# Keys evicted by two engines, side steps at other places, and weight casts issued later, in an eight-core encoder trunk

### Which function is being tuned?

```python
h = _rms_norm(x, norm_mix[i])
proj = h @ w_in[i]                       # 1024 -> 2560
q, k, v, g, u = jnp.split(proj, ...)
ret = _retention(q, k, v, g, ret_gn_gain[i])     # 4 heads of 128
ssm = _s5(u, ...)                                # 32 groups of 16 channels, 64 states, both directions
x = x + jnp.concatenate([ret, ssm], axis=-1) @ w_out[i]
...
# in _retention, one direction
kv = jnp.einsum('bhncd,bhnce->nbhde', kc * zeta[None, :, None, :, None], vc)
_, r_prev = lax.scan(step, zeros, kv)    # R = decay * R + kv
# in _s5
xr, xi = associative_scan(...)           # a complex scan over the sequence, in float32
```

### What does the change do?

- The keys of slot 1 (half of each head's) are evicted by VectorE with `tensor_scalar`, those of slot 0 still by ScalarE.
- Side steps stand in slots 1 (two), 2 and 3 (one each) of the rounds that hold retention, and in fewer of the late slots; in sequence 2's norm there are two at each tile instead of one or two.
- In the first norm the cast of the u weights is issued behind tile 2, the casts of head 0 behind tiles 9, 11 and 13, and those of heads 1 to 3 behind the norm.
- In sequence 0 all values are evicted by ScalarE, where VectorE did every second tile. Two zero fills of the block-diagonal table go to GpSimd. Three steps of the S5 tables come before the first tile instead of five.
- TensorE's lag-zero group goes from u tile 6 to 8, and the tap groups with it to later places.

```diff
+GATES = {1: 2, 2: 1, 3: 1}
 def scan_ops(s, hh, n):
     if s == 1:
         if hh == 0:
             return 1 if n >= 5 and n % 2 == 1 else 0
-        if hh == 1:
-            return 1 if n in SIDE and n < 18 else 0
-        if hh == 2:
-            return 1 if n in SIDE else 0
-        return (1 if hh == 3 else 2) if n >= 10 else 0
+        if hh < 4:
+            return GATES.get(n, 1 if n >= 16 else 0)
+        return GATES.get(n, 2 if n >= 10 else 0)
     if s == 2:
         if hh == 0:
-            return 1 if n >= 9 and n % 2 == 1 else 0
-        return 1 if hh == 1 and n >= 14 else 0
+            return 1 if n >= 7 and n % 2 == 1 else 0
+        return GATES.get(n, 1 if n in (16, 17) else 0) if hh == 1 else 0
     return 0
 def sum_ops(hh, n):
     if hh == 0:
         return 1 if n >= 12 else 0
-    if hh == 3:
-        return 1 if n >= 14 else 0
-    return 1 if n >= (10 if hh == 4 else 11) else 0
+    return GATES.get(n, 1 if n >= (14, 14, 18, 17)[hh - 1] else 0)
-FAR_U = {7: 0, 8: 1, 9: 2, 10: 3, 12: 4, 13: 5, 15: 6}
-FAR_M = {5: 7}
+FAR_U = {9: 0, 10: 1, 11: 2, 12: 3, 13: 4, 15: 5}
+FAR_M = {4: 6, 6: 7}
...
# pool_program
-            convert_in(gpsimd, cv_u(0), UNIT_U, 2048, 512)
+            for i in range(2):
+                gpsimd.memset(BD[i], 0.0).then_inc(*c_pool("bd", i))
# pool_norm
                 if s == 0:
-                    if 1 <= i < 13:
-                        h, part = divmod(i - 1, 3)
...
+                    if i == 2:
+                        convert_in(gpsimd, cv_u(0), UNIT_U, 2048, 512)
+                    if i in (9, 11, 13):
+                        convert_head(gpsimd, 0, (i - 9) // 2)
             if s == 0:
-                convert_in(gpsimd, cv_v(0), UNIT_V, 1536, 512)
...
+                for h in range(1, 4):
+                    for part in range(3):
+                        convert_head(gpsimd, h, part)
+                convert_in(gpsimd, cv_v(0), UNIT_V, 1536, 512)
                 gpsimd.dma_start(out=wO, in_=w_out_d).then_inc(*cv_o(0))
# act_norm
-                if i >= 3 and i % 2 == 1:
+                if i >= 3 and (s == 0 or i % 2 == 1):
                     t = i - 3
                     scalar.wait_ge(*p_v[s, t])
# act_ret
-            if n < 2:
+            if n == 0:
                 scalar.wait_ge(*p_trk[s, h, n])
# dve_s5_tables
-                    chained(vector, ops.memset(B[other, :, ds], 0.0))
# dve_norm
-                for _ in range(5):
+                for _ in range(3):
                     next(small)
-                if 0 <= i - 2 < 16 and (i - 2) % 2 == 1:
+                if s > 0 and 0 <= i - 2 < 16 and (i - 2) % 2 == 1:
                     vector.wait_ge(*p_v[s, i - 2])
                 if s == 2 and 2 <= i < 16:
-                    scan_next(vector, 2 - i % 2)
+                    scan_next(vector, 2)
# dve_u
-                if s == 1:
-                    scan_next(vector, 1)
# dve_ret
+            if n == 1:
+                vector.wait_ge(*p_trk[s, h, n])
+                if h == 0 and s > 0:
+                    vector.wait_ge(*st_sx[2][s])
+                src = pbb(keys_bank(n)).rearrange("p (j a d) -> p j a d", j=4, a=2)
+                for d, K in enumerate((Kf, Kb)):
+                    for a in range(2):
+                        c = h * 4 + d * 2 + a
+                        vector.tensor_scalar(out=K[:, n * 8 + a:(n + 1) * 8:2, :], in0=src[:, :, a, :], scalar1=ZFB[:, c:c + 1],
+                                             scalar2=None, op0=ALU.mult).then_inc(*v_K(s, h, d, a))
# pe_u
-                if s == 0 and t == 6:
+                if s == 0 and t == 8:
                     pe_lag(tensor)
# pe_ret, ahead of the first state product
-                    tensor.wait_ge(*a_K[s, h, 1, 1, 1])
+                    tensor.wait_ge(*a_K[s, h, 0, 1, 1])
+                    tensor.wait_ge(*v_K[s, h, 1, 1])
```

More of the change, by code:

```diff
@@ L382, in emit @@
         st_tap, st_wide = [sig("st_tap%d" % i, 16) for i in range(2)], sig("st_wide", 16)
-        p_lag, st_lag, l_wvf = sig("p_lag"), sig("st_lag", 16), sig("l_wvf", 16)
+        st_lag, l_wvf = sig("st_lag", 16), sig("l_wvf", 16)
         l_nm, l_xt = sig("l_nm", 16), [sig("l_xt%d" % i, 16) for i in range(NX)]
@@ L394, in emit @@
         p_grp, a_gs, a_qs, v_r, g_rot, g_qf, g_qb = sig("p_grp"), sig("a_gs"), sig("a_qs"), sig("v_r"), sig("g_rot"), sig("g_qf"), sig("g_qb")
-        p_trk, a_K, p_kv, v_R, a_Rbf = sig("p_trk"), sig("a_K"), sig("p_kv"), sig("v_R"), sig("a_Rbf")
+        p_trk, a_K, v_K, p_kv, v_R, a_Rbf = sig("p_trk"), sig("a_K"), sig("v_K"), sig("p_kv"), sig("v_R"), sig("a_Rbf")
         p_sc, v_Sm, p_o, a_sq, p_mean = sig("p_sc"), sig("v_Sm"), sig("p_o"), sig("a_sq"), sig("p_mean")
@@ L766, in convert_in, with convert_head @@
             gpsimd.dma_start(out=wI_unit(off, ncols), in_=w_in_cols(c0, ncols)).then_inc(*done)
+        def convert_head(gpsimd, h, part):
+            if part == 0:
+                convert_in(gpsimd, cv_h[h](0), unit_g(h), 1024 + h * 128, 128)
+            elif part == 1:
+                convert_in(gpsimd, cv_h[h](1), unit_q(1, h), 512 + h * 128, 128)
+            else:
+                convert_in(gpsimd, cv_h[h](2), unit_q(0, h), h * 128, 128)
         def pool_norm(gpsimd, s):
@@ L1390, in dve_far @@
             yield
-            for d, H, other in ((0, H0, H1), (1, H1, H0)):
+            vector.wait_ge(*c_pool["bd", 1])
+            for d, H in ((0, H0), (1, H1)):
                 ds = slice(d * 16, d * 16 + 16)
                 for B, BB in zip(BD, (BBr, BBi)):
-                    chained(vector, ops.memset(B[other, :, ds], 0.0))
-                    chained(vector, ops.tensor_copy(out=B[H, :, ds], in_=BB[H, :, :]))
+                    chained(vector, ops.tensor_copy(out=B[H, :, ds], in_=BB[H, :, :]), *(("bd",) if d and B is BD[1] else ()))
                 yield
@@ L1426, in dve_far @@
                 if q == 0:
-                    vector.wait_ge(*p_lag[0])
+                    vector.wait_ge(*p_tap["lag"])
                     tt(lagst[0:16, :, :].rearrange("p g c -> p (g c)"), pbf(tap_bank(3))[0:16, :], diagD[0:16, :, :].rearrange("p g c -> p (g c)"), ALU.add, "lag0")
@@ L1786, in pe_lag @@
                 inst = tensor.matmul(out, lhsT=BBi[:, g, :], rhs=Cn_[:, g, :], start=False, stop=True)
-            inst.then_inc(*p_lag(0))
+            inst.then_inc(*p_tap("lag"))
         def pe_taps(tensor, q):
             tensor.wait_ge(*c_far["C", q, 1])
+            if q == 0:
+                tensor.wait_ge(*c_dve["bd"])
             for gp in range(2):
@@ L1839, in pe_norm @@
                     if t >= 2:
-                        tensor.wait_ge(*done_by(a_V, v_V, t)[s, t - 2])
+                        tensor.wait_ge(*norm_by(a_V, v_V, s, t - 2))
                     for kt in range(8):
@@ L1855, in transposes @@
                     tensor.wait_ge(*norm_by(a_UJ, v_UJ, s, 7))
-                    tensor.wait_ge(*a_V[s, 14])
-                    tensor.wait_ge(*v_V[s, 15])
+                    tensor.wait_ge(*norm_by(a_V, v_V, s, 14))
+                    tensor.wait_ge(*norm_by(a_V, v_V, s, 15))
                 if m == 4:
```

### What does the profiler show before the change?

One profiled execution on the slowest core, in us unless ns is written; L12 is line 12 of the kernel. 1 busy time (PEld: TensorE's weight loads), 2 busy tenths in 40 slices (PEclk: granted clock), 3 DMA queues, 4 the chain that ended last, 5 costly groups with the idle time before them and its releaser, 6 DMA issues.

```text
span 2646.5 us, 39539 instructions; the slowest of 8 cores (2636.4 to 2646.5 us)
## 1 busy us (share of the span) xinstructions
PE 2380.0 (90%) x12744; PEld 1183.6 (45%) x12744; DVE 1804.9 (68%) x2371; ACT 1270.0 (48%) x1931; POOL 896.4 (34%) x962
## 2 busy tenths in 40 slices
PE   3798769876898699999999999999999999999998
PEld 1444336433554354444444544444444544444443
DVE  7667766777777545886797456976896356745752
ACT  4555554465446655551454355542552545533541
POOL 4207641476236521331232122331331113312330
PEclk9899979998999799999999999999999999999999
DMA  9822046686647384522423774414216765223212
GB/s 207 135 103 68 33 144 163 155 113 97 195 153 99 124 262 172 199 71 89 159 69 136 241 249 157 153 68 163 103 50 215 229 217 183 80 80 112 72 49 96
DMA packets 122375, 361.31 MB, mean 137 GB/s; under 512 B 22640, under 2 KB 52976, under 8 KB 107632
## 3 DMA queue, kind: packets, MB, share of 16 engines
q1 hardware_dynamic: 84336, 333.62, 37.5%
q0 software_dynamic: 37840, 25.17, 8.6%
HBM read 299.53 MB, written 112.71 MB: 156 GB/s over the span
## 4 chain that ended last, share of the span: by engine, by line
PE 74%; DVE 10%; issue 6%; ACT 5%; DMA 4%; POOL 1%; DVEq 0%; SPq 0%; ACTq 0%; POOLq 0%
PE ph L2152 31%; PE ph L2137 17%; PE ph L2102 6%; PE ph L1952 5%; PE ph L1873 3%; PE ph L1842 2%; PE ph L2085 1%; DVE big L1433 1%; DMA big<-x 1%; ACT big L1076 1%; DVE big L1598 1%; DMA big<-wU_s 1%; PE ph L1913 1%; DVE big L1626 1%; DVE big L1617 1%
## 5 line engine op out<-in xcount | busy, mean ns | idle before, releaser
L2152 PE MATMUL ph<-big 128*128 128x512 bf16 x4224 | 919.4, 381 | 15.9 <-DMA big<-wU_s 10.4
L2152 PEld LDWEIGHTS ph<-big 128*128 128x128 bf16 x4224 | 414.2, 98 | 520.0 <-issue 26.7
L2137 PE MATMUL ph<-big 128*128 128x512 bf16 x2112 | 457.0, 379 | 0.2 <-POOL big L884 0.2
L1749 DVE SCALAR_TENSOR_TENSOR big<-ph,big 128x1023 f32<-128x1023 f32 x264 | 338.1, 1281 | 143.2 <-ACT big L1196 85.3
L2137 PEld LDWEIGHTS ph<-big 128*128 128x128 bf16 x2112 | 206.6, 98 | 249.6 <-issue 0.9
L1952 PE MATMUL ph<-big 128*128 128x512 bf16 x1152 | 279.3, 389 | 20.7 <-DVE big L1598 18.3
L875 POOL TENSOR_TENSOR big<-big 128x1023 bf16<-128x1023 f32 x66 | 155.8, 2361 | 338.9 <-ACT big L1171 338.9
L795 POOL TENSOR_SCALAR big<-big 128x1 f32<-128x1 f32 x144 | 53.2, 370 | 624.3 <-ACT big L1178 376.3
L842 POOL TENSOR_TENSOR big<-big 128x512 bf16<-128x512 f32 x96 | 138.8, 1447 | 316.8 <-DVE big L1598 316.6
L1178 ACT ACTIVATE big<-big 128x1024 bf16<-128x1024 f32 x48 | 50.7, 1057 | 351.9 <-DVE big L1732 351.9
L1598 DVE TENSOR_TENSOR big<-ph,big 128x512 f32<-128x512 f32 x192 | 128.5, 683 | 81.8 <-ACT big L1057 66.4
(11 more groups left out here) (181 smaller groups left out, 3364.0 us busy)
## 6 DMA issues: line engine op xcount, KB each, us to landing
big<-wU_s SPq DMA_DIRECT2D x66, 1024.0 KB, 4.9
big<-x SPq DMA_DIRECT2D x96, 512.0 KB, 6.2
x_s<-big SPq DMA_DIRECT2D x48, 512.0 KB, 3.5
big<-x_s SPq DMA_DIRECT2D x48, 512.0 KB, 3.4
y<-big SPq DMA_DIRECT2D x48, 512.0 KB, 2.6
big<-wD_s SPq DMA_DIRECT2D x3, 5632.0 KB, 25.5
big<-s5far_s SPq DMA_DIRECT2D x6, 2048.0 KB, 10.9
big<-sx_s SPq DMA_DIRECT2D x6, 2048.0 KB, 9.9
```

The source lines that it names most:

```text
L1749: vector.scalar_tensor_tensor(out=A_[:, vg, p + 1:p + 1 + n], in0=z[:, 0:n], scalar=cw[:, ch, 0:1], in1=A_[:, vg, p + 1:p + 1 + n], op0=AL ...
L2137: inst = tensor.matmul(pbf(down_bank(i) + hf), lhsT=lhsT, rhs=wdn[:, c, hf * 512:(hf + 1) * 512], start=c == 0, stop=c == NCT - 1)
L2152: inst = tensor.matmul(ph[u % 2 * 2 + vg][:, hf * 512:(hf + 1) * 512], lhsT=wup[n % NWU][:, kt, vg, (c % 2) * 128:(c % 2 + 1) * 128], rhs= ...
```

### What were the times without the change?

| | |
|---|---|
| time, median of 3 runs | 2655.94 us |
| the profiled execution | 2648.06 us, span of its slowest core 2646.5 us |
| PE busy in the span | 2380.0 us, 90% |
| DVE busy | 1804.9 us, 68% |
| ACT busy | 1270.0 us, 48% |
| POOL busy | 896.4 us, 34% |
| first norm | PE products from about 30 to 95 us |
| heads of sequence 0 | about 173 to 380 us |

### Faster or slower?

Run time went up by 0.52%.

| | before | after |
|---|---|---|
| time, median of 11 runs each | 2654.88 us | 2664.89 us |
| ratio, 95% interval | | 1.0052 [1.003, 1.0074] |
| profiled execution, slowest core's span | 2646.5 us | 2663.0 us |
| PE busy | 2380.0 us | 2382.8 us |
| DVE busy | 1804.9 us | 1827.7 us |

What follows compares the result with a forecast made beforehand. It saw TensorE waiting on VectorE's scaling in the first norm and on key evictions and VectorE's last output in the heads. Gains of 10 + 10 = 20 us off 2655.9 gave 2636 us, range 2608 to 2660.

Steps and rivals of the forecast that it cites:

- The first norm gives about 10 us: First normalisation of sequence 0: value weights land 7 to 9 us sooner, VectorE sheds eight casts; about 10 us gained.
- Two kinds of stretch feel the change: Only sequence 0's first normalisation and the head stages of all three sequences feel the change, about 10 us each.
- the moved tap groups: Tap groups that move: they change nothing in what TensorE does, counted as zero.
- Each of twelve heads gains 0.5 to 1.5 us: Heads of all sequences: VectorE's key evictions and side steps moved out of the tail give 10 us in all.
- the other side: Heads: evictions and two side steps delay the state recurrence 2 us a head, 2670 us; no separate chance given.
- VectorE needs 1.4 to 2.8 us for four evictions: Heads, before the state products: four key evictions of 512 elements on VectorE should take 1.4 to 2.8 us.

### Why was the prediction wrong?

I forecast 2636 us, 20 us faster; the kernel took 2664.9 us, 10 us slower by the medians, half a per cent by the ratio. The main cause of the loss is the burst of weight casts that the change issues behind the first norm. Twelve of them go out in 10 us and take 94.6% of the DMA engines' time until 150 us; a 512 KB store of a table, 3.1 us before, took 33.12 us; ScalarE stood 22.8 us and TensorE 16.7 us, and sequence 0's u stage (the projection of u behind the first norm) grew by 20.2 us. With the casts held back until the stage's last table it took 77.4 us, as before the change. The second cause is VectorE's load in sequence 0's heads, 12.5 us: side steps early in the rounds, and the keys.

- *The first norm gives about 10 us: the value weights land sooner, VectorE is relieved, ScalarE can carry eight more evictions.* Right in size: 10.9 us, the weights 6.7 us sooner, where 7 to 9 had been forecast. The reason was narrower than told: with the casts alone put back the first u product came at 100.7 us (98.6 before the change, 87.7 with it), so the relief of VectorE gave nothing that shows.
- *Two kinds of stretch feel the change, the first norm and the heads; the moved tap groups count as zero.* So the u stage was put at nothing, and this is the step that failed. I counted what the casts no longer disturb and not what they disturb at their new place. The moved groups were indeed worth only 1 us beside the burst (97.0 us with them at their old places, against 98.0), but the casts moved into the one stage that stores tables through two buffers, where ScalarE can't go on until a store has landed. Before the change the last casts, of the output and gate weights, were issued at 94 us with little ahead of them and had landed by 123.6 us, 3 us ahead of the first such store at 126.5. With ten casts ahead of them they landed at 152 and 154.5 us, and the store, issued at 119.3, at 152.5.
- *Each of twelve heads gains 0.5 to 1.5 us, 10 us in all.* Wrong for sequence 0: its heads took 12.5 us longer. Right for the other eight taken together, which gained 7.3 us. I had read VectorE busy 33.46 us of 42 in a round and told of that as the other side's argument; it was the main line in sequence 0, where VectorE also builds the summing tables. There two side steps ahead of the state recurrence hold it up, 5.13 us from the evictions' start to the first state against 2.46 with the steps late, the steps themselves take longer in their early slots (65.5 us for the 40 large ones, before 58.3), and the keys add 1.65 us a head. From head 1's first gate product on, the heads of sequence 0 took 150.5 us before and 165.1 as changed; with the steps alone put back they fell by 10.7 us, with the keys alone by 7.2. Each costs more beside the other: alone, against the kernel before, the steps cost 7.4 us and the keys 3.9. With both put back and the casts spread, sequence 0's heads took 180.6 us, as before the change.
- *VectorE needs 1.4 to 2.8 us for four evictions.* Right: 1.65 us.
- *The other side: the recurrence is held back 2 us a head, twelve heads lose 24 us, 2670 us.* The mechanism was right and the count wrong: it held in four heads of twelve, where it cost 3 us a head. That the 2670 us came near the measured time is luck, as most of the loss came by another road, the casts.
- *The norms and u stages of sequences 1 and 2* weren't in the sum. They changed by -2.3 and +3.3 us and cancel.

The Trainium skill says in "DMA: Bandwidth & Descriptors", "Queues, rings and completion order", that every DMA engine takes turns between its queues, a packet at a time. By that rule a store on SyncE's queue should get its share beside GpSimd's casts and not wait for their end. It did get its share, as the trace agrees, and it came late all the same. The DMA engines from 134 to 146 us, while the store was under way (packets, MB, share of 16 engines; q0 is GpSimd's queue, q1 SyncE's):

```profile
DMA packets 91, 1.41 MB, mean 117 GB/s; under 512 B 28, under 2 KB 28, under 8 KB 49
q0 software_dynamic: 45, 1.34, 101.7%
q1 hardware_dynamic: 45, 0.05, 1.4%
```

The two queues moved the same number of packets, one for one, but 41 of GpSimd's carry 32 KB each and hold an engine for about 4.7 us (my estimate, from 101.7% of 16 engines for 12 us), while SyncE's hold it for 0.06 us. So SyncE's small packets, the store's among them, waited behind long ones of a cast. The long packets are those of the output and gate weights: the ten casts ahead of them had landed by 133 us. A run with only these two in flight shows the same harm: with the casts spread over the heads a load of 512 KB, issued right behind them, took 25.8 us, where it takes 3.6 with the burst at its place behind the norm. No run moved these two and left the other ten in the burst, so how much of the 20 us they would save alone is open.

### What carries over to other kernels?

A transfer that is moved off one critical load lands on another: before moving it, list what waits for a DMA in the new place (a store through two buffers counts), and give it out in pieces between those. With the pieces spread, the same deferral that had cost half a per cent became part of a gain of 0.9%. Look at the packets too: turns taken one for one don't protect small packets from long ones. Side work in an engine's idle slots should come behind the short instruction that starts a recurrence. Work taken over from another engine pays where the helper has room (1 us a head in sequence 2) and costs where the helper sets the pace: 6.6 us of keys on VectorE cost sequence 0 between 3.9 and 7.2 us, by what else stood there.

### What did the runs show of the hardware?

A cast of weights by DMA is dear in engine time: 5.93 MB took 94.6% of 16 engines for 64 us, at first in packets mostly under 512 bytes, at the end in packets of 32 KB of about 4.7 us each. Issued at three different places, casts delayed in turn a store (33.12 us in place of 3.1), a load of head weights (TensorE waited 16.5 us) and a load of gains (VectorE waited 18.9 us).

A long wait is followed by slow work. TensorE was busy 4.37 us of the 17 us from 136 to 153 us. By its timeline the tap products, two at a time, took 0.59 us ahead of the 16.7 us wait and 1.06 us for 7 us behind it, and the granted clock there was 0.50:

```profile
153.00:160.00 7.00, 2.23 (x11) 1.30 (x12) 4.94 (x5) 7.00 (x12) 0.00 (x0) 0.50 0.37 124
150.00:186.00 36.00, 24.90 (x126) 12.92 (x127) 22.05 (x18) 25.61 (x40) 0.00 (x0) 0.80 0.34 115
```

That is the lower of the two levels, 1.2 GHz in place of 2.4; from 150 to 186 us the mean was 0.80. With the casts held back, and no such wait, it was 1.00 from 105 to 165 us. By my estimate it cost about 3 us (seven pairs 0.85 us apart instead of 0.43), and so is a part of why a wait of 16.7 us made the stage 20.2 us longer.
